# Order of expert units and of the first modulation loads in a two-layer diffusion trunk

## The diff under test

The unit order: after 48 units the old order alternates the lanes eight times and ends with six wide units; the new one takes three wide and one narrow unit three times, then five wide units, and ends with five narrow ones. The pass that ends last, and is added up after the last unit, is then pass 3 instead of pass 4. The modulation tiles: all 8 are issued in one row, the last two into the work buffer instead of into reused ring slots, and the input `xT` is issued behind them; the mixer's tiles begin at ring slot 0.

```diff
-LANE_ORDER = [0] * 5 + [1, 0, 0] * 4 + [1, 0, 1] + [0, 1] * 13 + [0, 1] + [0, 1] * 8 + [0] * 6
+LANE_ORDER = [0] * 5 + [1, 0, 0] * 4 + [1, 0, 1] + [0, 1] * 13 + [0, 1] + [0, 0, 0, 1] * 3 + [0] * 5 + [1] * 5
+LAST_PASS = 3
...
+        def ada_first_tile(n):
+
+            return ring[:, n, :] if n < RING else work[:, (n - RING) * SLOT:(n - RING + 1) * SLOT]
...
-            return (i + (ADA_FIRST if l == 0 else 0)) % RING
+            return i % RING
...
-        TAKEN = {q: ENDS[q] + (2 if q == BY_FEATURE else 1) for q in range(4)}
-        RETURNED = {q: TAKEN[q] + 1 for q in range(4)}
+        TAKEN = {q: ENDS[q] + (2 if q == BY_FEATURE else 1) for q in (0, 1, 2, 4)}
+        RETURNED = {q: TAKEN[q] + 1 for q in TAKEN}
...
-            def ada_first(n):
-
-                if n >= RING:
-                    sp.wait_ge(sem("ada_used"), n + 1 - RING)
-                sp.dma_start(ring[:, n % RING, :], ins["ada"][0, n]).then_inc(sem(f"full{n % RING}"), 16)
-
-            for n in range(RING):
-                ada_first(n)
-            sp.dma_start(cst[:, 0:8], ins["cst"][:, 0:8]).then_inc(sem("cst_in"), 16)
-            for name, dst in [("xT", xT), ("bada", bada), ("lnp", lnp), ("rv", rv)]:
+            for n in range(ADA_FIRST):
+                sp.dma_start(ada_first_tile(n), ins["ada"][0, n]).then_inc(ada_first_full(n), 16)
+                if n == 0:
+                    sp.dma_start(cst[:, 0:8], ins["cst"][:, 0:8]).then_inc(sem("cst_in"), 16)
+            for name, dst in [("bada", bada), ("xT", xT), ("lnp", lnp), ("rv", rv)]:
                 sp.dma_start(dst[:], ins[name]).then_inc(sem("params_in"), 16)
...
-            for n in range(RING, ADA_FIRST):
-                ada_first(n)
-
...
-                        sp.wait_ge(sem("ada_used"), ADA_FIRST - RING + i + 1)
+                        sp.wait_ge(sem("ada_used"), i + 1)
...
                 for b in range(4):
-                    back(4, b, BACK_BANKS[b])
+                    back(LAST_PASS, b, BACK_BANKS[b])
```

More of the change, by code:

```diff
@@ L336, in m2, with ada_first_full @@
             return moe_ring[:, MOE_SLOTS[s], :].rearrange("p (c n) -> p c n", c=2)
+        def ada_first_tile(n):
+            return ring[:, n, :] if n < RING else work[:, (n - RING) * SLOT:(n - RING + 1) * SLOT]
+        def ada_first_full(n):
+            return sem(f"full{n}" if n < RING else f"ada_full{n - RING}")
         def mix_slot(l, i):
-            return (i + (ADA_FIRST if l == 0 else 0)) % RING
+            return i % RING
         fills = {}
         count = [0] * RING
-        for n in range(ADA_FIRST):
-            count[n % RING] += 16
+        for n in range(RING):
+            count[n] += 16
         for l in range(L):
@@ L433, in build_program @@
                 added[e] = n
-        for e in [(4, "y")] + [(4, b) for b in range(4)]:
+        for e in [(LAST_PASS, "y")] + [(LAST_PASS, b) for b in range(4)]:
             n += 1
@@ L437, in build_program @@
         ALL_ADDED = n
+        returned, n = {}, 0
+        for m in range(len(UNITS)):
+            for e in back_at(m):
+                n += 1
+                returned[e] = n
+        for b in range(4):
+            returned[(LAST_PASS, b)] = n + b + 1
         def added_before(m):
@@ L639, in ada_pair @@
                     pe.wait_ge(sem("ada_row"), n // 2 - 1)
-                for k, (s, full, count) in enumerate(slots):
-                    pe.wait_ge(sem(full), count)
+                for k, (tile, full, count) in enumerate(slots):
+                    pe.wait_ge(full, count)
                 for c in range(KC):
-                    for k, (s, full, count) in enumerate(slots):
-                        last = mm(ada_rows(n + k), cS[:, c, :], slot8(s)[:, c, :], start=(c == 0), stop=(c == KC - 1))
+                    for k, (tile, full, count) in enumerate(slots):
+                        last = mm(ada_rows(n + k), cS[:, c, :], shaped(tile, (KC, TW))[:, c, :],
+                                  start=(c == 0), stop=(c == KC - 1))
                         if c == KC - 1:
@@ L661, in _ @@
             for n in range(0, ADA_FIRST, 2):
-                ada_pair(n, [((n + k) % RING, f"full{(n + k) % RING}", 16 * ((n + k) // RING + 1)) for k in range(2)],
-                         sem("ada_used"))
+                ada_pair(n, [(ada_first_tile(n + k), ada_first_full(n + k), 16) for k in range(2)], sem("ada_used"))
                 if n % 4 == 2 and n > 2:
@@ L679, in early_pair @@
                     s, full = fills[(0, f"ada{n + k}")]
-                    slots.append((s, f"full{s}", full))
+                    slots.append((ring[:, s, :], sem(f"full{s}"), full))
                 ada_pair(n, slots, sem("tile_used"))
@@ L2250, in add_part @@
                 def add_part(q, b, src):
-                    dve.wait_ge(sem("moe_back"), 4 * q + b + 1)
+                    dve.wait_ge(sem("moe_back"), returned[(q, b)])
                     two = accT[:, 2 * b:2 * b + 2, :]
@@ L2297, in experts @@
                     between(m)
-                take_pass(4)
+                take_pass(LAST_PASS)
                 for b in range(4):
-                    add_part(4, b, BACK_BANKS[b])
+                    add_part(LAST_PASS, b, BACK_BANKS[b])
                 dve.wait_ge(sem("moe_added"), ALL_ADDED)
```

## The computation

```python
mod = (jax.nn.silu(cvec) @ P['w_ada'][l] + P['b_ada'][l])[:, None, :]
sh1, sc1, g1, sh2, sc2, g2 = jnp.split(mod, 6, axis=-1)
mix, ctx_tensors = _token_mixer(x * (1.0 + sc1) + sh1, P, l, ctx)   # begins with h @ w_in
...
for e in range(N_EXPERTS):
    y = (jax.nn.silu(xt @ P['moe_w_gate'][i, e]) * (xt @ P['moe_w_up'][i, e])) @ P['moe_w_down'][i, e]
    out = out + gates[:, e:e + 1] * y
```

## Where the time went without the edit

| what | value |
|---|---|
| median of 3 runs | 1861.95 us |
| the profiled execution, its span | 1860.7 us, 1858.9 us |
| TensorE busy | 1769.2 us, 95% of the span |
| VectorE, ScalarE busy | 559.5 us, 233.8 us |
| moved | 511.80 MB, mean 275 GB/s |
| expert tiles | 336 of 1024 KB, median 22.0 us from issue to landing |

### One profiled run, no edit

The page is one execution under the profiler, slowest core; times in us unless marked ns, Lnnn a source line. Parts: engine busy times, 40 slices in busy tenths (PEclk is TensorE's granted clock), DMA queues, the critical chain, the costliest instruction groups (busy, mean ns, idle before and its releaser), DMA issues.

```text
span 1858.9 us, 36365 instructions
## 1 busy us (share of the span) xinstructions
PE 1769.2 (95%) x16334; PEld 1368.5 (74%) x16334; DVE 559.5 (30%) x1388; ACT 233.8 (13%) x501; POOL 11.6 (1%) x24
## 2 busy tenths in 40 slices
PE   6998899999999999989998999999999999899896
PEld 3876688888888788878888888767676666556653
DVE  1244531259991324444234210110011010001103
ACT  0121131020000232213103000000000000000002
POOL 0000000000000000000000000000000000000000
PEclk9999999999999999999998999999999999999998
DMA  9434433357863433211356999999999999999894
GB/s 385 172 109 161 175 124 138 115 219 299 323 267 142 174 117 114 92 50 47 121 231 250 363 419 420 419 421 421 421 420 422 421 420 420 421 421 419 338 421 185
DMA packets 73755, 511.80 MB, mean 275 GB/s; under 512 B 9346, under 2 KB 10818, under 8 KB 12036
## 3 DMA queue, kind: packets, MB, share of 16 engines
q1 hardware_dynamic: 72964, 508.88, 68.1%
q0 software_dynamic: 640, 0.66, 0.1%
HBM read 507.80 MB, written 1.70 MB: 274 GB/s over the span
## 4 chain that ended last, share of the span: by engine, by line
PE 56%; DMA 4%; DVE 1%; SPq 1%; issue 0%; ACT 0%; DVEq 0%; ACTq 0%
PE bank L631 15%; PE bank L1244 11%; PE bank L1236 7%; PE bank L1286 5%; PE bank L1258 5%; DMA area<-in_moe 4%; PE bank L1013 3%; PE bank L1269 2%; PE bank L1297 1%; SPq L553 1%; PE bank L855 1%; PE bank L839 1%; PE bank L815 0%; PE bank L1251 0%; PE bank L845 0%
## 5 line engine op out<-in xcount | busy, mean ns | idle before, releaser
L631 PE MATMUL bank<-hT,area 128*128 128x256 f32 (+1 forms) x2080 | 463.4, 383 | 5.3 <-DVE hT L1730 5.3
L631 PEld LDWEIGHTS bank<-hT,area 128*128 128x128 f32 (+1 forms) x2080 | 393.6, 191 | 68.1 <-issue 10.9
L1244 PE MATMUL bank<-area,mixer 128*64 128x256 f32 x2240 | 252.4, 380 | 11.6 <-DMA area<-in_moe 10.5
L1725 DVE TENSOR_TENSOR hT<-hT,bank 128x256 f32<-128x256 f32 (+1 forms) x154 | 61.1, 397 | 610.3 <-ACT hT L1645 534.7
L1244 PEld LDWEIGHTS bank<-area,mixer 128*64 128x64 f32 x2240 | 163.5, 137 | 102.4 <-issue 33.2
L1236 PEld LDWEIGHTS bank<-mixer,area 128*64 128x64 f32 x3584 | 150.1, 137 | 18.0 <-issue 17.1
L1236 PE MATMUL bank<-mixer,area 128*64 128x96 f32 x3584 | 158.0, 247 | 0.6 <-ACT mixer L1634 0.6
L1286 PE MATMUL bank<-area,hT 128*64 128x512 f32 x560 | 126.9, 595 | 2.3 <-DMA area<-in_moe 2.3
L631 PEld LDWEIGHTS bank<-mixer,area 128*128 128x128 f32 x896 | 103.3, 192 | 6.3 <-issue 6.2
L631 PE MATMUL bank<-mixer,area 128*128 128x128 f32 x896 | 104.7, 275 | 0.0
L1258 PE MATMUL bank<-area,hT 128*128 128x512 f32 (+1 forms) x224 | 103.0, 603 | 0.0
(11 more groups left out here) (325 smaller groups left out, 1454.7 us busy)
## 6 DMA issues: line engine op xcount, KB each, us to landing
area<-in_moe SPq DMA_DIRECT2D x336, 1024.0 KB, 22.0
area<-in_mix SPq DMA_DIRECT2D x62, 1024.0 KB, 5.0
area<-in_ada SPq DMA_DIRECT2D x48, 1024.0 KB, 6.3
area<-in_dense SPq DMA_DIRECT2D x33, 1024.0 KB, 8.3
cst<-in_cst SPq DMA_DIRECT2D x1, 2237.5 KB, 19.7
xT<-in_xT SPq DMA_DIRECT2D x1, 1024.0 KB, 16.3
out_yT<-xT SPq DMA_DIRECT2D x4, 256.0 KB, 2.2
mixer<-in_wbB SPq DMA_DIRECT2D x2, 256.0 KB
```

Of the source, the lines that this page charges most:

```text
L631: last = mm(out, a, b, start=(n == 0), stop=(n == len(pairs) - 1), **kw)
L1244: last = mm(out[64 * g:64 * g + 64], x[:, c, 64 * g:64 * g + 64], m8(tiles[g])[:, c, :], start=(c == 0), stop=(c == KC - 1))
L1725: mul = lambda o, a, b: v.tensor_tensor(o, a, b, ALU.mult)
```

## Timing with the edit

Change in run time: -0.51%.

The changed kernel takes 1852.69 us (median of 8 runs, 1850.33 to 1854.29) against 1861.89 us before (8 runs): ratio 0.9949, 95% interval 0.9934 to 0.9965, 9.2 us less. The profiled execution spans 1850.6 us (1858.9 before); TensorE is busy for 1766.2 us and 511.80 MB are moved, as before.

A forecast was written before the change was run, and what follows sets the result against it. The prediction took the first modulations, before the input projection, and the expert weight transfers from about 1,050 us on as the bounds. 1861.95 - 4.3 (start) - 5 (order) is 1852.6; it predicted 1852.5 us, range 1846 to 1860.

The forecast's parts named there:

- The start: First modulations: six more tiles in one row need 14.9 us, last pair starts at about 24 us, input hidden; 4.3 us saved.
- the wait for a ring slot: Start: the last modulation pair waited for its tiles until 28.37 us, queued behind the input and after this wait.
- That TensorE carries the early start to the experts: Between start and expert part: the 4.3 us taken off the path is carried by TensorE to the expert part.
- The order, cause of the loss: Six wide units take about 10.2 us each, their tiles 7.5; then nothing is consumed until 1754.97 and the ring runs full.
- The order, size of the loss: Between 1740 and 1760 us transfers fell to 242 GB/s from 421: 8.5 us lost, of which 5 would be saved.
- What was to stay: Expert part: 2 to 5 us of loss stays, from denser wide units and a turn of some 3 us added to the gap.
- The fear that both places overfill the ring: Slower case: the dense wide stretch overfills the ring, 8 us, and the gap still costs 11: about 1868 us; slower 0.03.
- The chance of 0.55 that the prediction gave to "faster": Whole kernel: chances of the outcome were faster 0.55, same 0.42, slower 0.03, beside a range of 1846 to 1860 us.

The follow-up runs named there:

- the loads alone: The changed kernel with the old unit order and pass 4 last again, so only the new modulation loads: 1855.9 us against 1860.68, ratio 0.9975.
- thinner wide units: The changed kernel, last nine units of pass 4 without the second half of the inputs in gate and up products, all tiles still loaded: 1852.31 us.
- The two parts alone: Only the new modulation loads on the kernel before, 1855.9 us; only the new unit order with pass 3 last on it, 1857.94 us; both against 1860.68.
- the later timing of the kernel before: The unchanged kernel before, timed again beside the follow-up runs: 1860.68 us (29 runs).

## Looking back

### Why the prediction was right, and which step of it was not

The prediction was 1852.5 us, 4.3 us from the start and 5 us from the order; 1852.69 us was measured. The main cause is twofold. The input now comes behind all eight modulation tiles, worth 5.2 us: with only the input and three small loads put back in their old place the kernel took 1857.84 us. And the wide units (one expert, three tiles each), on which TensorE falls behind the transfers, no longer stand right before the 15 us gap without expert work ahead of the looped pass, worth 2.7 us alone (1857.94 against 1860.68 us, interval 0.7 to 4.7).

- The start, forecast 4.3 us: right in the time. With the loads alone 1855.9 against 1860.68 us, 4.8 us less (2.4 to 6.9). The way there was not that of the sum. The last pair of tiles was in at 25.27 us, not at the 24 of the forecast, and 28.37 before: six tiles took 16.1 us instead of 14.9, and the earlier landing is worth 3.1 us. In the changed kernel's profile that pair also ran in 3.65 us instead of 5.14, which the sum had not counted, so the projection came 4.6 us sooner; but with the loads alone the pair took 5.33 us, mostly at 1.2 GHz, and the projection came 2.7 us sooner, so this part comes and goes with the execution. That the wait for a ring slot was a part of the delay was wrong: without the wait but with the input in its old place the pair started at 28.36 us, as before.
- That TensorE carries the early start to the experts and it is not waited away there: right by the medians, the time fell by as much with the old order.
- The order, cause of the loss: right. The six wide units ended in a lag, and the gap then ran the queue dry. With the old order and half of the gate and up matmuls of those six units left out, the loss went and the time was 1852.06 us, 3.8 us less than with them whole.
- The order, size of the loss: this is the step that failed, and another error beside it hid a part of it. The prediction took 8.5 us of missing bandwidth as 8.5 us on the path, and let 2 to 5 of it stay, 5 saved. Eight of the sixteen transfer engines had fallen some 11 us behind the other eight by then. For 13 us only those ahead were idle; those behind, on which every tile waits, were idle for about 4 us. From the 61st to the last expert tile the kernel before took 696.08 us and the changed one 692.01; all five profiles without that lag before the gap took 692.0 to 692.2 us. So 4.1 us is what was to be had in this execution, and all of it was had.
- What was to stay: it did not. The dense wide stretch lost 2.1 us of bandwidth where the forecast feared it, but with the dip taken away by thinner wide units the tiles took 692.20 us and the kernel 1852.31 us, so it was not on the path. The last 8 us of the transfers ran at half rate; there the eight engines behind finish alone. At the gap itself nothing was lost any more (420 GB/s), and its length was 14.9 us as before; the added turn of the last narrow unit did not lengthen it.
- The fear that both places overfill the ring, 1868 us: it did not happen. The forecast took 10.2 us for each wide unit and let them fall 16 us further behind. A wide unit took 9.03 us in the dense stretch, against 7.5 for its tiles, since the 10.2 had held 1.1 us of handing back another pass's result. Two of its sums do not follow from its own figures either: 14 wide units at 2.7 us less three narrow ones at 4 give 26 us, not 16, and five narrow units at 4 us win back 20, not 15.

That the sum came within 0.2 us is luck. By the medians the order gave some 3 us instead of 5 and the loads some 5 instead of 4.3, and each of these is uncertain by 2 us. The two parts alone sum to 7.5 us; the change as a whole gave 9.2, or 8.0 against the later timing of the kernel before (1860.68 us); the intervals of the parts cover the difference. The chance of 0.55 that the prediction gave to "faster" fits its own range only if any gain clear of noise counts, since the whole range lies within 1% of the time before.

### What to carry to other kernels

Look at the share of busy transfer engines beside the GB/s: a stretch at half rate may be half of the engines idle while the other half, which sets the time, goes on, and then the bandwidth missing there is worth only the time in which all of them stand (here 4.0 us out of 8.5). Put work that falls behind its loads away from a gap in consumption, and work that is ahead of its loads right before it. In a saturated queue the bytes issued ahead of what the next step waits for are its delay: moving 1 MB behind it let the next step start 3.1 us sooner here, while taking away a slot wait behind a full queue gave nothing.

### What the runs showed of the hardware

The sixteen parts of a 1 MB tile drift apart while the queue never empties. In the kernel before and the changed one it was 3.4 to 3.5 us between the first and the last at the 61st tile, 6.4 to 6.5 at the 137th, 9.6 at the 237th, and 12.6 at the 299th in the kernel before; when the queue ran dry the spread fell to 1.6 us, and at the end it was 1.6 us there against 7.6 in the changed kernel. Eight of the sixteen engines are behind: at that 299th tile eight parts landed within 4.4 us and the other eight 10.6 to 12.6 us after the first, and in the drains the DMA share is near 0.5 (0.56 and 0.49). The Trainium skill, in "DMA: Bandwidth & Descriptors", section "Why a DMA increments its semaphore by 16 and not by 1", says that the engines of a transfer finish independently and that only the full count means that the data is there; the trace agrees, with parts up to 12.6 us apart. Why one group is slower was not tried and stays open.

TensorE's clock after waits of nearly one length was not the same in each execution: the last modulation pair ran in 3.65 us after 2.74 us of idle time in the changed kernel and in 5.33 us after 2.87 us with the loads alone, there at a granted clock of 0.59 and 0.55.
